# Feed-forwards that turn X unscaled, a rewritten setup, and another static order in the hybrid layers

**Trace summary.** How to read it: one execution, slowest core, us unless ns; L and a number is a source line. 1 busy time by engine, 2 the same in 40 slices (tenths; PEclk the granted TensorE clock), 3 DMA queues, 4 the chain that set the end, 5 groups by cost and what they waited for, 6 DMA issues and landing times. The chain is left out here.

```text
span 2042.0 us, 27186 instructions
## 1 busy us (share of the span) xinstructions
PE 1849.7 (91%) x10536; PEld 1444.8 (71%) x10536; DVE 1370.5 (67%) x2666; ACT 844.4 (41%) x1600; POOL 309.2 (15%) x354
## 2 busy tenths in 40 slices
PE   7999998999999999999999999899997776877776
PEld 6999897899989999878899699786553222322222
DVE  5698567668666765767676577766675675775754
ACT  5333456633353334565333544443332323323323
POOL 0000212000000002210000000002443333433331
PEclk9999998999999999999999999999999999999999
DMA  7665541567566754416674223169999999999996
GB/s 260 202 229 189 178 151 55 177 203 235 181 204 227 248 179 142 157 63 212 211 246 148 68 95 113 49 219 379 398 421 421 421 421 421 422 421 421 421 422 274
DMA packets 223638, 505.54 MB, mean 248 GB/s; under 512 B 8244, under 2 KB 174870, under 8 KB 190742
## 3 DMA queue, kind: packets, MB, share of 16 engines
q1 hardware_dynamic: 186438, 235.29, 34.7%
q0 software_dynamic: 36864, 268.45, 31.9%
q10 hardware_dynamic: 208, 0.06, 0.0%
HBM read 502.72 MB, written 1.05 MB: 247 GB/s over the span
## 5 line engine op out<-in xcount | busy, mean ns | idle before, releaser
L276 DVE TENSOR_TENSOR LOWS<-RAW,HIGH 128x2048 fp32r<-128x2048 f32 (+2 forms) x148 | 338.8, 2299 | 30.7 <-ACT HIGH L264 29.9
L264 ACT ACTIVATE HIGH<-RAW 128x2048 fp32r<-128x2048 f32 (+2 forms) x148 | 283.8, 1926 | 114.3 <-DMA RAW<-in_ffn_w_gate 34.1
L285 PE MATMUL PB<-HTR,HIGH 128*128 128x256 f32 (+2 forms) x1064 | 307.1, 289 | 0.0
L286 PE MATMUL PB<-HTR,HIGH 128*128 128x256 f32 (+2 forms) x1064 | 304.9, 287 | 0.0
L287 PE MATMUL PB<-HTR,LOWS 128*128 128x256 f32 (+2 forms) x1064 | 304.5, 286 | 0.0
L2508 PE MATMUL PB<-RAW,HTF 128*128 128x512 f32 x416 | 199.5, 614 | 50.1 <-ACT HTF L2855 50.1
L2508 PE MATMUL PB<-HIF,HTF 128*128 128x512 f32 x352 | 171.1, 612 | 44.8 <-ACT HTF L2855 44.8
L285 PEld LDWEIGHTS PB<-HTR,HIGH 128*128 128x128 f32 (+1 forms) x1064 | 199.9, 188 | 5.8 <-issue 0.2
L286 PEld LDWEIGHTS PB<-HTR,HIGH 128*128 128x128 f32 (+1 forms) x1064 | 198.3, 186 | 5.5
L287 PEld LDWEIGHTS PB<-HTR,LOWS 128*128 128x128 f32 (+1 forms) x1064 | 198.2, 186 | 4.2
L2887 POOL DMA_INDIRECT RAW<-in_c_experts,BIG x104 | 99.8, 959 | 666.3 <-DVE BIG L2710 497.1
(11 more groups left out here) (466 smaller groups left out, 4049.4 us busy)
## 6 DMA issues: line engine op xcount, KB each, us to landing
RAW<-in_ffn_w_gate SPq DMA_DIRECT2D x32, 1024.0 KB, 5.4
RAW<-in_ffn_w_up SPq DMA_DIRECT2D x32, 1024.0 KB, 5.7
RAW<-in_ffn_w_down SPq DMA_DIRECT2D x32, 1024.0 KB, 5.0
RAW<-in_w_in SPq DMA_DIRECT2D x23, 1120.0 KB, 5.6
RAW<-in_w_mod SPq DMA_DIRECT2D x20, 1024.0 KB, 5.2
BIG<-in_ffn_w_gate SPq DMA_DIRECT2D x12, 1024.0 KB, 6.4
BIG<-in_ffn_w_up SPq DMA_DIRECT2D x12, 1024.0 KB, 7.9
BIG<-in_ffn_w_down SPq DMA_DIRECT2D x12, 1024.0 KB, 5.0
```

Source lines behind the costliest of these rows:

```text
L264: e.activation(u.h, u.raw, ACT.Copy).then_inc(*high_done.up())
L276: e.tensor_tensor(u.l, u.raw, u.h.bitcast(F32), ALU.subtract).then_inc(*low_done.up())
L285: e.matmul(o, lh, rh, start=k == 0, stop=False)
L286: e.matmul(o, lh, rl, start=False, stop=False)
```

**Old kernel.**

| what | value |
|---|---|
| time, median of 3 runs (lowest to highest) | 2042.15 us (2039.68 to 2044.48) |
| span of the profiled execution | 2042.0 us (the median's own time is 2042.15 us) |
| busy: TensorE, VectorE, ScalarE | 1849.7, 1370.5, 844.4 us |
| TensorE busy, 0 to 19 us (setup) | 4.34 of 19.00 us |
| 19 to 211.4 us (feed-forward 0) | 192.40 of 192.40 us |
| 211.4 to 370.2 us (hybrid 0) | 147.20 of 158.80 us |
| 762 to 921 us (hybrid 1) | 145.96 of 159.00 us |
| VectorE busy, 70 to 172 us (six `w_mod_2` tiles, all summed twice) | 88.45 of 102.00 us |
| VectorE busy, 624 to 726 us (feed-forward 2, none summed twice) | 74.29 of 102.00 us |
| DMA share, 1360 to 2042 us (the experts) | 0.98, 403 GB/s |

**Reference program.**

```
def rmsnorm(x, g):
    return x * rsqrt(mean(x * x, axis=-1) + EPS) * g
def swiglu(x, w_gate, w_up, w_down):
    return (silu(x @ w_gate) * (x @ w_up)) @ w_down
def hybrid_layer(x, ...):                         # run twice; x is 256 x 1024, D_FF 2816
    x = x + 0.5 * swiglu(rmsnorm(x, ffn1_norm), ffn1_w_gate, ffn1_w_up, ffn1_w_down)
    h = rmsnorm(x, mix_norm) @ w_in               # 1024 x 3080
    ... three attentions: relative positions (6 heads), top-64 selection (5), latent (5)
    x = x + concatenate([o_a, o_b, o_c]) @ w_out
    x = x + 0.5 * swiglu(rmsnorm(x, ffn2_norm), ffn2_w_gate, ffn2_w_up, ffn2_w_down)
    return x
def second_block(x, c, ctx, c_ctx, ...):
    mod = silu(c) @ w_mod + b_mod                 # 6 x 1024; mod_c likewise from c_ctx
    ... a token mixer over x and ctx, then 128 gathered experts for each token, a norm
```

**Change tried.** The constants' columns, which were loaded as rows and turned on TensorE, come ready as one array `c_cols`, and X in two halves. TensorE runs eight small matmuls on ONES at the start. A feed-forward turns X itself; the reciprocal root RSTD is made meanwhile, spread over the columns by two matmuls of ONES with a diagonal (`factors`), multiplied into the gate ahead of SiLU, and into the sum that updates X together with the 0.5. The very first tile is split in two halves. The tiles of `w_mod_2` that are summed twice are spread over three feed-forwards, and the context steps of feed-forward 3 come at every other f. In the hybrid layers some entries of ORDER move, a product is begun ahead of its rest, and some waits name a later or an earlier event.

```diff
+        MODS = [(0, 1, 2, 8, 9, 10), (3, 4, 5, 11, 12, 13), (6, 7, 14, 15, 16, 17), (18, 19, 20, 21, 22, 23)]
+        mods_before = [n for few in MODS for n in few]
+        MOD_READ = {n: sum(1 + (m < 8) for m in mods_before[:x + 1]) for x, n in enumerate(mods_before)}
         def plan_ffn(i):
             l, which = i // 2, i % 2 + 1
...
                 made["high"] += 1
                 if u.split:
                     e.wait_ge(slot_in[u.slot].sem, 16 * u.visit)
+                    if u.n == 0:
+                        e.activation(u.h[:, 0:4, :], u.raw[:, 0:4, :], ACT.Copy).then_inc(*first_high.up())
+                        e.activation(u.h[:, 4:8, :], u.raw[:, 4:8, :], ACT.Copy).then_inc(*high_done.up())
+                        continue
...
+
+        def setup_sync(e, load):
+            x = A["x"].rearrange("o (b p) n -> p (o b) n", p=128)
+            e.dma_start(IDENT, A["c_cst"][:, 0:128]).then_inc(*ident_in.up())
+            e.dma_start(X[:, :, 0:512], x[:, :, 0:512]).then_inc(*x_in[0].up())
+            e.dma_start(COLS[:, 0:192], A["c_cols"]).then_inc(*cols_in.up())
+            e.dma_start(X[:, :, 512:1024], x[:, :, 512:1024]).then_inc(*x_in[1].up())
+            load(3)
+            e.dma_start(CST[:, 128:768], A["c_cst"][:, 128:768]).then_inc(*rest_in.up())
+            e.dma_start(FREE[96:98, 6:16, :], A["c_mask"]).then_inc(*rest_in.up())
         def setup_scalar(e):
-            for name, n in rows:
...
-                e.dma_start(ROWS[COL[name]:COL[name] + n, :], v).then_inc(*cst_in.up())
             e.wait_ge(*ones_done.next())
-        fn_in, fn_out = sig("fn_in"), sig("fn_out")
...
-
-        N_CST = 16 * (1 + len(rows) + 4)
-
         def setup_tensor(e):
-            e.wait_ge(cst_in.sem, N_CST)
-            e.transpose(PB[4][:, 0:nrow], ROWS[0:nrow, :], IDENT[0:nrow, 0:nrow])
-            e.transpose(PB[7][:, 0:64], ROWS2[0:64, :], IDENT[0:64, 0:64]).then_inc(*rows_turned.up())
+            e.wait_ge(ones_done.sem, 1)
+            for _ in range(8):
+                e.matmul(PB[4][:, 0:128], ONES[:, :], ONES[:, :], start=True, stop=True)
+            e.wait_ge(ident_in.sem, 16)
         def setup_vector(e):
             e.memset(ONES[:, :], 1.0).then_inc(*ones_done.up())
...
-                stay_awake(e, 4, 3)
-            turn_tensor(e, F_HN, TURN_FFN)
+            turn_tensor(e, X, TURN_FFN, updated(X_BEFORE[i]) if i else [x.at(16) for x in x_in])
+
+            def factors():
+                e.wait_ge(diagonal_rstd.sem, i + 1)
+                e.wait_ge(up_done.sem, base + 1)
+                for b in range(2):
+                    last = e.matmul(PB[7][:, b * 128:(b + 1) * 128], ONES[:, :], F_DG[:, b, :], start=True, stop=True)
+                last.then_inc(*rstd_full.up())
             def down(f):
                 w, c = FFN[i]["down"][f // 2], f % 3
...
-                    tile_ready(e, wg)
-                    mm3_arriving(e, [(bank[:, 0:256], weight_halves(wg, q), HT)])[0].then_inc(*gate_done.up())
+                    mm3_arriving(e, [(bank[:, 0:256], weight_halves(wg, q), HT)],
+                                 {0: first_low.at(1), 4: low_done.at(1)})[0].then_inc(*gate_done.up())
                     second = slice(128, 256)
                     mm3(e, PB[5][:, 0:256], weight_halves(wg, second), HT).then_inc(*gate_done.up())
                     tile_ready(e, wu)
                     mm3(e, ups(0), weight_halves(wu, q), HT).then_inc(*up_done.up())
+                    factors()
                     mm3(e, PB[5][:, 256:512], weight_halves(wu, second), HT).then_inc(*up_done.up())
                 elif f == 0:
...
-                kc = f - 5
-                if context and 0 <= kc < 8:
+                    if f == 1 and x == 0:
+                        factors()
+                kc = f // 2 - 3
...
                     last.then_inc(*mod_summed.up())
             down(21)
-        def ffn_vector(e, i, pieces):
+        def ffn_vector(e, i):
+            pieces = PIECES_FFN
             l, which = i // 2, i % 2 + 1
             base = 22 * i
             context = i == 3
             name = f"ffn{which}_norm"
-            normed_vector(e, pieces, F_HN)
             if i == 0:
-                columns_vector(e)
-                lows_upto(e, 1)
+                e.wait_ge(cols_in.sem, 16)
+                e.wait_ge(ident_in.sem, 16)
             turn_vector(e, lambda kc: col(name, l * 8 + kc), TURN_FFN)
             if i == 0:
+                lows_upto(e, 1)
+            rstd_vector(e, pieces)
+            e.wait_ge(*rs_done.next())
+            if i == 0:
                 condition_vector(e)
+            e.tensor_scalar(HALF_RSTD, RSTD, 0.5, None, ALU.mult).then_inc(*v_step.up())
+            for b in range(2):
+                x = e.tensor_scalar(F_DG[:, b, :], IDENT, RSTD[:, b:b + 1], None, ALU.mult)
+            x.then_inc(*diagonal_rstd.up())
+            lows(e, FFN[i]["gate"][0])
+            lows(e, FFN[i]["up"][0])
+            e.wait_ge(*rstd_full.next())
+            e.tensor_copy(F_RB, PB[7][:, 0:256]).then_inc(*v_step.up())
+            e.wait_ge(*v_step.last())
             def modulation(t, n, w):
                 a = F_ACC[:, w, :]
...
                 if f % 2 == 0:
                     lows(e, FFN[i]["gate"][j])
                     lows(e, FFN[i]["up"][j])
+                e.wait_ge(up_done.sem, base + f + 1)
+                e.tensor_tensor(F_SG[:, c, :], PB[4 + c][:, 0:256], F_RB, ALU.mult).then_inc(*scaled.up())
                 e.wait_ge(*silu_done.next())
                 e.tensor_tensor(F_PR[:, c, :], ups(f), F_SG[:, c, :], ALU.mult).then_inc(*prod_done.up())
...
-                    e.scalar_tensor_tensor(xv, PB[2 * b + h][:, :], 0.5, xv, ALU.mult, ALU.add).then_inc(*x_done.up())
-
-        def ffn_scalar(e, i, pieces, ready, x_before):
+                    e.scalar_tensor_tensor(xv, PB[2 * b + h][:, :], HALF_RSTD[:, b:b + 1], xv, ALU.mult, ALU.add).then_inc(*x_done.up())
+
+        def ffn_scalar(e, i):
+            pieces = [(b, lo, hi, x_done.at(X_BEFORE[i] + n) if i else x_in[lo // 512].at(16)) for b, lo, hi, n in PIECES_FFN]
             l, which = i // 2, i % 2 + 1
             base = 22 * i
             context = i == 3
             name = f"ffn{which}_norm"
-            normed_scalar(e, pieces, ready, x_before, F_HN, 0 if i else 1)
+            sqrt_ready(e)
             if i == 0:
-                e.wait_ge(*cols_done.next())
+                e.wait_ge(cols_in.sem, 16)
+            early = 2 if i else 0
+            squares_pieces(e, pieces[:early], F_HN)
             turn_scalar(e, lambda kc: col(name, l * 8 + kc), TURN_FFN)
+            if i == 0:
+                highs_upto(e, 1)
+            squares_pieces(e, pieces[early:], F_HN)
+            sqrt_scalar(e, RSTD)
             if i == 0:
                 condition_scalar(e)
             for f in range(22):
...
                 if f % 2 == 0:
                     highs(e, FFN[i]["gate"][j])
                     highs(e, FFN[i]["up"][j])
-                e.wait_ge(up_done.sem, base + f + 1)
-                if f >= 3:
-                    e.wait_ge(prod_done.sem, base + f - 2)
-                e.activation(F_SG[:, c, :], PB[4 + c][:, 0:256], ACT.Silu).then_inc(*silu_done.up())
+                e.wait_ge(*scaled.next())
+                e.activation(F_SG[:, c, :], F_SG[:, c, :], ACT.Silu).then_inc(*silu_done.up())
                 if context and f == 3:
                     sqrt_scalar(e, SM[:, 2:4])
                 if f % 2 == 0:
...
         ORDER = [("prod", p, b) for p in range(4) for b in range(2)]
         ORDER += [("prod", 4, 0), ("latent_turn",), ("prod", 4, 1), ("prod", 5, 0), ("index_turn",), ("prod", 5, 1), ("uq",),
                   ("prod", 6, 0), ("prod", 6, 1), ("ukv",), ("prod", 7, 0), ("dots", 1), ("prod", 7, 1), ("heads", 0, 2),
-                  ("prod", 8, 0), ("heads", 2, 4), ("dots", 0), ("prod", 8, 1), ("score", 0)]
-        FILL = {0: [("prod", 9, 0)], 1: [("prod", 9, 1)], 2: [("prod", 10, 0)], 3: [("prod", 10, 1)],
-                4: [("heads", 4, 7), ("heads", 7, 10)], 6: [("heads", 10, 14)]}
+                  ("prod", 8, 0), ("dots", 0), ("heads", 2, 4), ("prod", 8, 1), ("score", 0)]
+        FILL = {0: [("prod", 9, 0)], 1: [("prod", 9, 1)], 2: [("prod", 10, 0)], 3: [("begin", 10, 1), ("heads", 4, 6)],
+                4: [("prod", 10, 1), ("heads", 6, 8)], 5: [("heads", 8, 10)], 6: [("heads", 10, 14)]}
+        BEGUN = [tuple(a) for f in FILL.values() for what, *a in f if what == "begin"]
+        SELECT_AT = {0: 0, 1: 1, 2: 2, 3: 3, 4: 4, 6: 5, 7: 6, 8: 7}
         PIECES_AT = {7: 3, 8: 3, 9: 3, 10: 2, 11: 3, 12: 2, 13: 3, 14: 2, 15: 2}
-        HALVES_AT = {4: 0, 7: 1, 11: 2, 15: 3}
+        HALVES_AT = {7: 1, 11: 2, 15: 3}
         pieces_ = []
         for i in range(NP):
...
-                if what == "prod":
+                if what in ("begin", "prod"):
                     p, b = a
                     w, n = t["in"][p], 2 * p + b
...
```

(145 more changed lines are left out.)

23 lines of the change are left out of this document (11 added, 12 removed).

**Outcome.** New time over old: 0.9884, so faster.

The kernel after takes 2018.77 us (median of 4 runs, 2015.70 to 2022.59), the kernel before 2043.32 us beside it (4 runs, 2039.68 to 2045.03): a ratio of 0.9884, 95% interval 0.9866 to 0.9902, so 24 us faster (20 to 27). The forecast was 2023 us, with 2012 to 2035 as its range. The profiled execution has a span of 2020.8 us.

A forecast was written before the change was run, and what follows sets the result against it. TensorE was taken to bound the feed-forward stages and DMA the final expert stage; TensorE's gaps and extra work summed as -4 - 11 + 2 - 3.5 - 5 + 3 = -18.5 us, giving 2023 us, range 2012 to 2035.

The forecast's parts named there:

- The frame: Whole kernel: TensorE bounds the feed-forward stages, DMA the final expert stage, so time taken from earlier stages comes off the end.
- The setup: Kernel start: first weight product near 13 to 14 us instead of 18.97; counted as 4 us saved rather than 5.5.
- The three starts: Boundaries before three feed-forwards: without squares, root and scaling ahead of the turn, 3.7 us saved each, 11 us in all.
- The broadcast of the factors: Two matmuls spreading the row factors in each feed-forward return about 0.5 us each, 2 us lost for four.
- The allowance for VectorE's chain: Feed-forwards: gate multiply before SiLU in all 88 steps, and double modulation tiles loading the next two; 3 us lost.
- the slower way: Feed-forwards: 0.42 us multiply and 0.38 SiLU exposed in all 88 steps, +70 against about -22, near 2090 us; slower: chance 0.07.
- The context step: Inside feed-forward 3: TensorE's 3.8 us wait should vanish with wider spacing; entered in the sum as 3.5 us saved.
- The hybrid layers: Both hybrid layers: new order saves about 5 us of 7.2 us waiting for weight lows and 6.1 for heads.

**Why the prediction was right, and where its terms were not.**

The main cause of the measured 24 us: waits of TensorE between and inside the stages were removed or shortened by moving work in the static order, and in the hybrid layers part of the time that TensorE spent at half clock (1.2 instead of 2.4 GHz) behind such waits went with them. With the hybrid edits alone the kernel was 12.0 us faster, with the setup and the feed-forwards alone 8.2.

**The frame held.** The prediction said that TensorE bounds the stages up to the experts, that DMA bounds the experts, and that time taken earlier comes off the end. The part from the mixer's first update of X to the end took 699.1 us before and 699.3 after.

**The setup (forecast -4 us) was sized right.** The forecast was an earlier first product, less what the next tile's later split gives back. The first product came 5.7 us earlier (18.97 to 13.30 us), and feed-forward 0 gave back about 1.3: among other things its products started every 0.21 us, half pace, for 4.7 us (to 18.0 us) where they did for 3.4 us before (to 22.4 us), and then waited 0.4 and 0.2 us. With the old setup the first product came at 18.15 to 18.97 us in four profiles, so the usual gain is nearer 5 than 5.7; feed-forward 0 took 190.66 to 192.11 us in them and 192.60 with the new one.

**The three starts (forecast -11 us) were sized nearly right.** Of the work between two feed-forwards the squares, the root and the scaling were to go. The three starts took 7.57, 7.41 and 7.56 us from the first update of X to the first product, and now take 4.24, 4.31 and 4.25: -9.7. What is left is the update itself, the turning and one split.

**The broadcast of the factors (forecast +2 us for four) was about right.** In feed-forward 1 the products behind these matmuls come some 0.45 us later for them. Feed-forward 1 is 1.11 us longer with one more tile that is summed twice, feed-forward 2 is 1.82 us longer with two more; if a tile costs the same in both, that is 0.71 us for a tile and 0.40 for the factors.

**The allowance for VectorE's chain (+3 us) was not needed as a wait, and the slower way did not come.** The prediction feared a multiply and a SiLU exposed in all 88 steps. VectorE was busy 34.6 us more, but inside feed-forwards 1 and 2 TensorE waited 0 and 0.2 us in all: the chain for step f has the whole of the gate and up products of step f + 1 to hide in. What grew in these two is TensorE's own work, by about 2 us for the three tiles that moved in (at 0.71 us); feed-forward 0, which lost three, did not get shorter for it.

**The context step (forecast -3.5 us) gave what was forecast, and feed-forward 3 lost it again.** The context steps, eight small turnings for the second block inside feed-forward 3, made TensorE wait for 3.8 us, and with their wider spacing this wait is gone. Yet the stage took 193.38 us, as before (193.37). What failed is that the earlier start of the stage was counted as pure gain: the load of one weight tile did not move with it. It is issued 3.73 us behind the update of X in both kernels, while the first product comes 3.3 us sooner; so ScalarE was still held behind this tile when it should have made the first SiLU, the first down product waited 2.36 us, and TensorE ran at a granted clock of 0.55 behind that. With that tile's split moved behind the first SiLU the stage took 189.56 us. The prediction looked at SiLU's chain as a cost per step and not at the first step of a stage, where nothing is there to hide it.

**The hybrid layers (forecast -5 us) were mis-sized by more than a factor of two: 13.4 to 13.6 us.** The mechanism was right, the order removed most of the waits for weight lows and for heads, but the prediction counted wait rows only. By the traces TensorE's idle time fell by 7.3 us in the two layers, and the time in which the same 962 matmuls of each layer were busy fell by 6.3. So two things were missing. First, the clock: TensorE's granted clock fell from 1.00 to 0.52 behind a wait of 3.6 us for weight lows, and 18 matmuls started in 3.50 us where 30 do at full clock. With the waits left as they were and idle matmuls run in them, the clock stayed at 1.00, the layers got 2.1 and 2.4 us shorter and the kernel 3.3; hybrid 1 unchanged took 154.48 and 156.30 us in two executions, so its part is known only roughly. The new order kept a stretch of 4 us at 0.59 and 0.60 in each layer. The Trainium skill ("TensorE: Matmul & The Clock Gate", section "What's actually happening") says that the default state is throttled and that activity releases the throttle; the trace agrees, 0.52 behind the idle wait and 1.00 behind the same wait filled. Second, the prediction allowed for 5 us of idle time to go, and 7.3 went; one line that makes one weight tile's lows ahead of ten other operations of VectorE took 5.7 us off the kernel, although 1.6 us in a layer came back as a wait for GpSimd.

**The sum came out close, 2023 against 2018.77 us, partly by luck: its errors ran against each other.** The forecast added up to 18.5 us. By the stages of the two profiles the hybrid layers gave 8.6 us more than forecast and the setup, with feed-forward 0, 0.4 more; the three starts gave 1.3 less, and feed-forwards 1 to 3 together got 2.9 us longer instead of 1.5. That makes 24.8 us, of which the profiles keep 21.2 because of one more thing: the mixer, which is not touched, took 226.3 us in this profile against 223.0 before. That rise is probably not the change's: over the seven profiles the mixer took 220.7 to 226.3 us, 221.1 with the setup and feed-forwards alone, 222.1 with the hybrid edits alone and 223.4 in the kernel after with the one split moved, and one wait for ScalarE in it was 2.2 us in this profile and 0.6 to 0.9 in the six others. What sets it was not tried.

**What to carry to other kernels.**

A wait on TensorE of a few microseconds in a stretch that is otherwise dense should be priced at its length plus what the matmuls behind it lose at half clock; the busy time of the same number of matmuls in two traces shows this part, the wait rows don't. When the start of a stage is brought forward, ask whether the loads of its weights come forward too: a late tile's split that stands ahead of the first link of a chain is paid for in the stage's first step, where nothing hides it. And a scale that commutes with a product can be taken out of the start of a stage and applied later, where there is time to compute it.

**What the runs showed of the hardware that was not expected.**

The granted clock fell behind a wait of 2.36 us (0.55 over the next 3.4 us), behind one of 2.28 us (0.59 over 4 us) and behind one of 2.95 us (0.52 over 9 us, in which TensorE was busy for 7.79). Behind the single wait of 1.6 us for GpSimd it stayed at 1.00.

The eight matmuls on ones at the very start, 1.07 to 4.73 us, did not bring the first products to full clock: TensorE sat idle for 4.82 us before them, and they started every 0.21 us from 13.30 to 18.0 us, at a granted clock of 0.50. Whether they would have been slower still without the eight was not tried.
